# Halves only for rows 4 to 7 of each late group, six rows by halves in the next stage, splits, gates and one convolution step moved

## The chip, the cores and the metric

One core of one Trainium2 chip runs the whole program. The metric is the device time of one execution in microseconds (us), the median over several runs. The profile is of one further execution.

## The reference

Two transformer-like blocks of depth 2, one after the other, over 512 tokens of width 1024 (the first block also has 256 context tokens). The change lies in the second block and in the last group of the first. Cut to that, in float32:

```python
def swiglu_2(h, w_gate, w_up, w_down):
    return (silu(h @ w_gate) * (h @ w_up)) @ w_down          # 1024 -> 2816 -> 1024

for l in range(2):
    hdn = swiglu_2(rms_norm(x, norm_pre[l, 0]), ffn1...)      # stages a0, a1
    x = x + 0.5 * rms_norm(hdn, norm_post[l, 0])
    h = rms_norm(x, norm_pre[l, 1])
    if l == 0: mix = concat(moba_attention(...), lru(...) * gelu(...)) @ ab_w_out   # in0, out0
    else:                                                      # in1, out1
        gate_b, gate_c, xt = split(h @ c_w_in)
        mix = (gate_b * causal_conv3(gate_c * xt)) @ c_w_out
    x = x + rms_norm(mix, norm_post[l, 1])
    hdn = swiglu_2(rms_norm(x, norm_pre[l, 2]), ffn2...)      # stages b0, b1
    x = x + 0.5 * rms_norm(hdn, norm_post[l, 2])
```

## The kernel before

**Layout.** x is kept transposed: 8 chunks of 128 channels by 512 tokens. Weights come from HBM as panels of 128 x 2048 (8 chunks of input by 256 outputs, so two output rows of 128), 1 MB each, through two raw buffers. SyncE issues the load of panel n when panel n - 2 is split. A panel is split into a high and a low part: ScalarE copies it to WH (`ac_split`), VectorE subtracts to WL (`ve_split`), which waits for the copy. A product takes three matmuls (high x high, high x low, low x high). WH and WL have four slots, so a panel can be split once the fourth panel before it has been used. `SPLITS` says beside which panel each split is done; at late groups the splits of the next stage's first three panels are listed apart as `late`.

**Order of stages.** ff1.down2 | a0.up0, down0, up1, down1, up2, down2 | in0, attention | out0 | b0.up0 ... b0.down2 | a1 ... | in1 | out1 | b1 ... b1.down2 | end. The five down2 groups have inner size 6 chunks, the two out groups 8. These seven are the late groups, computed by `te_late`; what follows each of the first six (a0.up0, in0, b0.up0, a1.up0, in1, b1.up0) begins in `te_wide`.

**A late group** makes 8 result rows (m = 0 to 7). Before, all eight are made for tokens 0 to 255 (h = 0), then all eight for 256 to 511 (h = 1). Each result goes on by halves: VectorE adds it to Y or X (`result`, lines 2386, 2203; in the out groups ScalarE copies it, 2773), ScalarE squares it (2228), VectorE sums the squares over m into SS (2235). `te_part` turns SS into sums per token (535), ScalarE takes the square root (2217), VectorE the reciprocal (2222), `te_spread` transposes it over the partitions (546).

**The boundary.** With the root known, VectorE makes each chunk c of the new x: `start` (2365), `x` (2371; in ff1's boundary only 2355), ScalarE its high part XH (2338), VectorE its low part XL (2347); ScalarE and VectorE also square and sum the new x for the stage's own norm. `ac_boundary` and `ve_boundary` write this order out by hand, with the late splits in it. Chunks (c, 0) for c = 0 to 5 are made between the results (m, 1) for m = 2 to 7.

**The wide start.** `te_wide` takes the next stage's rows 0 to 3 over k = 0 to 7 as the chunks come, first for h = 0, then for h = 1; rows 4 and on are made whole. The stage's own root is taken by halves too. It is applied to results, not to x: RN (ScalarE, line 2275, shown as YS) is the root over all tokens, and VectorE multiplies each result by it. Eight PSUM banks are handed round: `place(m)` gives bank m for m < 4, then 4, 7, and from m = 6 on m % 2. `wait_bank` makes TensorE wait for the last reader of a bank.

**Up stages.** Even rows are gates, odd rows ups. VectorE: `gated(c)` = gate row x RN (2453), ScalarE: silu, VectorE: x RN (2483), x up row (2487, "hidden", which frees the up row's bank), ScalarE: HH, VectorE: HL. The first two chunks are done together (`first_two`).

**Convolution.** in1 has 24 rows; from row 16 on VectorE does per row: u (2538), product with the gate (2561), y = tap 0 (2563, TENSOR_SCALAR), two more taps (2566), product (2569), and the low part of the chunk (2555) after ScalarE's high part (2550).

Of the kernel before, what the change touches and what calls it, by code (L numbers as in the profile page):

```python
# [126 lines left out]
TOKEN_HALVES = [slice(0, SEQ // 2), slice(SEQ // 2, SEQ)]  # L127
# [4 lines left out]
def place(m):  # L132

    return {4: 4, 5: 7}.get(m, m if m < 4 else m % 2)
# [41 lines left out]
def program(nc, xT, cvec, cols, panels, ada_panels, w_four, lru_gates, mats, rope1, rope2, dft_x, dft_c, masks,  # L176
# [168 lines left out]
    def emit(te, ac, ve, gp, sp):  # L345
# [119 lines left out]
        def te_wide(name, stage, n, XH, XL, evac, before, beside=None):  # L465

            p0 = FIRST[name]
            for h, cols in enumerate(TOKEN_HALVES):
                for k in range(NC):
                    if h == 0 and k == 2:  # L470
                        te_part(before, 1)
                    if h == 0 and k == 4:
                        te_spread(before, 1)
                    if h == 1 and k == 1:
                        te_part(stage, 0)
                    if h == 1 and k == 4:
                        te_spread(stage, 0, 1)
                    te.wait_ge(*V[(stage, "XL", k, h)])
                    for m in range(4):
                        if h == 0 and k == 0:  # L480
                            te.wait_ge(*L[p0 + m // 2])
                            wait_bank(m)
                        t = te_product(m, slot_of(p0 + m // 2), m % 2, k, XH, XL, cols, NC - 1)
                        if h == 1 and k == NC - 1:
                            B.up(t, (name, m))
                            if m % 2:
                                B.mark(("panel", p0 + m // 2))
                            evac(m, place(m))
            te_part(stage, 1)
            for m in range(4, 2 * n):  # L490
                te.wait_ge(*L[p0 + m // 2])
                if beside:
                    beside(m)
                wait_bank(place(m))
                for k in range(NC):
                    t = te_product(place(m), slot_of(p0 + m // 2), m % 2, k, XH, XL, slice(0, SEQ), NC - 1)
                B.up(t, (name, m))
                if m == 4:
                    te_spread(stage, 1, 1)
                if m % 2:  # L500
                    B.mark(("panel", p0 + m // 2))
                evac(m, place(m))
            if beside:
                beside(2 * n)

        def late_bank(m, h):

            return (2, 3, 4)[(m + 1) % 3] if h else place(m)

        def te_late(name, nk, XH, XL, ready, evac, before):  # L510

            p0 = FIRST[name]
            for h, cols in enumerate(TOKEN_HALVES):
                for m in range(NC):
                    if h == 1 and m == 2:
                        te_part(before, 0)
                    if h == 1 and m == 3:
                        te_spread(before, 0)
                    te.wait_ge(*L[p0 + m // 2])
                    to = late_bank(m, h)  # L520
                    wait_bank(to)
                    for k in range(nk):
                        if h == 0 and m == 0:
                            ready(k)
                        t = te_product(to, slot_of(p0 + m // 2), m % 2, k, XH, XL, cols, nk - 1)
                    B.up(t, (name, m, h))
                    if h == 1 and m % 2:
                        B.mark(("panel", p0 + m // 2))
                    evac(m, h, to)

        def te_part(name, h):
            te.wait_ge(*V[(name, "SS", h)])
            wait_bank(5)
            for j in (2 * h, 2 * h + 1):
                t = te.matmul(PS[:, 5, j:j + 1], SS[:, j * P:(j + 1) * P], one[:], start=True, stop=True)
            T.up(t, (name, "part", h))
            bank(5, A, name, "root", h)

        def te_spread(name, h, pre=0):

            to = 6 if pre else 6 + h
            if not (pre and h):
                wait_bank(to)
            te.wait_ge(*V[(name, "inv", h)])
            for j in (2 * h, 2 * h + 1):
                t = te.transpose(PS[:, to, j * P:(j + 1) * P], RC[:, j:j + 1].broadcast_to([P, P]), EYE)
            T.up(t, (name, "bc", h))
            if not pre:
                bank(to, V, "rooted", name, h)
            elif h:  # L550
                bank(to, A, name, "RS")
# [1648 lines left out]
        def ve_last_result(m, h):  # L2200
            cols, down = TOKEN_HALVES[h], "ff1.down2"
# [12 lines left out]

        def ac_half_root(name, h):
            ac.wait_ge(*T[(name, "part", h)])
            A.up(ac.activation(RC[:, 2 * h:2 * h + 2], PS[:, 5, 2 * h:2 * h + 2], ACT.Sqrt, bias=eps[:], scale=1.0 / D),
                 (name, "root", h))

        def ve_half_inverse(name, h):  # L2220
            ve.wait_ge(*A[(name, "root", h)])
            V.up(ve.reciprocal(RC[:, 2 * h:2 * h + 2], RC[:, 2 * h:2 * h + 2]), (name, "inv", h))

        def ac_half_square(name, m, h, src):
            cols = TOKEN_HALVES[h]
            if m >= 3:
                ac.wait_ge(*V[(name, "added", m - 2, h)])
            A.up(ac.activation((SQ[m % 2] if m else SS)[:, cols], src[:, cols], ACT.Square), (name, "square", m, h))

        def ve_half_sum(name, m, h):  # L2230
            cols = TOKEN_HALVES[h]
            ve.wait_ge(*A[(name, "square", m, h)])
            if m > 1:
                ve.wait_ge(*V[(name, "added", m - 1, h)])
# [3 lines left out]
        def ac_boundary(before, producer, result, stage, high, store=None):  # L2238

            late = SPLITS["late", FIRST[producer]]  # L2240

            def chunk(c, h):
# [3 lines left out]
                else:  # L2246
                    high(c, h)
                    ac_half_square(stage, c, h, X[:, c, :])

            for m in range(NC):  # L2250
                if m % 2 == 0:
# [856 lines left out]
```

## Time and profile before

| | us |
|---|---|
| median of 3 runs | 3903.14 (3898.26 to 3911.97) |
| profiled execution | 3898.4 |
| its span | 3897.1 |
| TensorE busy | 3699.9 (95%) |
| VectorE busy | 1835.7 (47%) |
| ScalarE busy | 1193.6 (31%) |

Mean granted TensorE clock: 0.968 of full speed. A row of a timeline is: start, duration, engine, line, operation, output <- inputs, shapes, count, and in brackets the idle time before it and what ended it. Operations of one engine overlap by some 0.08 us, so a queue without waits advances by a little less than the durations. Back-to-back matmuls overlap too: the distance of their starts is what counts, not their duration. Panels in the code are numbered; the lines of a helper stand for all its callers.

### The profile page before, as it was taken

Reading aid. Unit: us, or ns where it says so; the run is one execution under the profiler, and the core shown is the slowest. Engines: PE = TensorE matmul, PEld = TensorE weight load, DVE = VectorE, ACT = ScalarE, POOL = GpSimd, SP = SyncE. Lnnn points to the kernel's source line nnn. Section 1 sums busy time; section 2 is a strip of 40 time slices with the busy share of each in tenths; the row PEclk is TensorE's granted clock in tenths of the full one; section 3 lists DMA queues with packets and bytes.
Section 4 is the critical chain, followed back from the end, with each engine's and each line's share of the span. In section 5 each row is a group of like instructions: output and inputs, shape, how many; then the busy total and the mean of one; then the engine's idle time right before and its main releaser. Section 6 shows DMA issues by size and latency. Waiting matters only on the chain.

```text
span 3897.1 us, 50698 instructions
## 1 busy us (share of the span) xinstructions
PE 3699.9 (95%) x21622; PEld 3099.5 (80%) x21622; DVE 1835.7 (47%) x2667; ACT 1193.6 (31%) x1684; POOL 144.5 (4%) x122
## 2 busy tenths in 40 slices
PE   7989889999999888999999999799999999999998
PEld 5866778888887567888888887588888888888887
DVE  4125654222253375433554467664446444566445
ACT  3125243111132253322432233442224223324222
POOL 0000310000000011000000002000000000000000
PEclk9999799999999987999999999899999999999999
DMA  6414201111121100222322222122222222312221
GB/s 259 162 61 174 78 33 66 65 61 62 62 76 65 61 2 33 93 95 95 114 101 97 97 88 76 44 87 98 97 87 98 98 97 87 108 65 99 97 97 65
DMA packets 49358, 341.30 MB, mean 88 GB/s; under 512 B 5568, under 2 KB 7776, under 8 KB 9456
## 3 DMA queue, kind: packets, MB, share of 16 engines
q1 hardware_dynamic: 41616, 301.09, 21.5%
q0 software_dynamic: 5216, 34.88, 2.3%
q8 instruction: 173, 2.83, 0.3%
q10 hardware_dynamic: 2304, 2.10, 0.2%
q14 instruction: 49, 0.40, 0.0%
HBM read 335.95 MB, written 2.10 MB: 87 GB/s over the span
## 4 chain that ended last, share of the span: by engine, by line
PE 84%; DVE 7%; ACT 3%; issue 3%; DMA 1%; POOL 1%; DVEq 0%; SPq 0%; ACTq 0%; POOLq 0%
PE PS L428 48%; PE PS L461 18%; PE PS L430 7%; PE PS L1189 2%; PE PS L1205 1%; DVE WL L405 1%; PE PS L1244 1%; ACT WH L400 1%; PE PS L1777 1%; DVE nmax_a L1339 1%; PE PS L1486 1%; PE PS L741 1%; PE PS L1219 1%; PE PS L811 1%; DMA ada_start<-in_ada_panels 0%
## 5 line engine op out<-in xcount | busy, mean ns | idle before, releaser
L405 DVE TENSOR_TENSOR WL<-raw,WH 128x2048 fp32r<-128x2048 f32 x260 | 595.2, 2291 | 298.7 <-ACT WH L400 298.7
L400 ACT ACTIVATE WH<-raw 128x2048 fp32r<-128x2048 f32 x260 | 494.9, 1906 | 543.8 <-PE PS L428 346.6
L428 PE MATMUL PS<-XH_ff,WH 128*128 128x512 f32 x640 | 249.7, 390 | 0.7 <-DVE GA_ff L2161 0.7
L428 PE MATMUL PS<-XH_ff,WL 128*128 128x512 f32 x640 | 249.6, 390 | 0.0
L428 PE MATMUL PS<-XL_ff,WH 128*128 128x512 f32 x640 | 249.6, 390 | 0.0
L2180 DVE TENSOR_TENSOR GA_ff<-PS,GA_ff 128x512 f32<-128x512 f32 (+1 forms) x63 | 36.0, 599 | 319.6 <-PE PS L430 212.2
L428 PE MATMUL PS<-XH_a,WH 128*128 128x512 f32 x448 | 174.3, 389 | 0.0
L428 PE MATMUL PS<-XL_a,WH 128*128 128x512 f32 x448 | 174.3, 389 | 0.0
L428 PE MATMUL PS<-XH_a,WL 128*128 128x512 f32 x448 | 174.3, 389 | 0.0
L428 PE MATMUL PS<-XH_b,WH 128*128 128x512 f32 x448 | 174.3, 389 | 0.0
L428 PE MATMUL PS<-XL_b,WH 128*128 128x512 f32 x448 | 174.3, 389 | 0.0
L428 PE MATMUL PS<-XH_b,WL 128*128 128x512 f32 x448 | 174.3, 389 | 0.0
L461 PE MATMUL PS<-XHq,WH 128*128 128x512 f32 (+1 forms) x416 | 155.5, 374 | 2.8 <-DVE U2b L2538 1.8
L461 PE MATMUL PS<-XHq,WL 128*128 128x512 f32 (+1 forms) x416 | 149.8, 360 | 0.0
L461 PE MATMUL PS<-XLq,WH 128*128 128x512 f32 (+1 forms) x416 | 149.6, 360 | 0.0
L428 PEld LDWEIGHTS PS<-XH_ff,WH 128*128 128x128 f32 x640 | 119.9, 187 | 26.6 <-DVE WL L405 1.1
L428 PEld LDWEIGHTS PS<-XH_ff,WL 128*128 128x128 f32 x640 | 119.9, 187 | 25.7
L428 PEld LDWEIGHTS PS<-XL_ff,WH 128*128 128x128 f32 x640 | 119.9, 187 | 25.4
L2038 DVE SCALAR_TENSOR_TENSOR X<-PS,mod,X 128x512 f32<-128x512 f32 x88 | 54.5, 650 | 167.5 <-PE PS L430 113.2
L461 PE MATMUL PS<-XH_a,WH 128*128 128x512 f32 (+1 forms) x320 | 114.8, 359 | 7.4 <-DVE RS L2453 6.8
L461 PE MATMUL PS<-XH_b,WH 128*128 128x512 f32 (+1 forms) x320 | 113.4, 354 | 6.8 <-DVE RS L2453 6.8
L2136 ACT ACTIVATE HH_ff<-GA_ff 128x768 fp32r<-128x768 f32 (+1 forms) x44 | 32.5, 740 | 283.2 <-DVE GA_ff L2180 281.1
(454 smaller groups left out, 9188.7 us busy)
## 6 DMA issues: line engine op xcount, KB each, us to landing
raw<-in_panels SPq DMA_DIRECT2D x260, 1024.0 KB, 4.8
ada_at<-in_ada_panels SPq DMA_DIRECT2D x24, 1024.0 KB, 4.8
ada_win<-in_ada_panels POOLq DMA_DIRECT2D x18, 1024.0 KB, 5.1
ada_start<-in_ada_panels POOLq DMA_DIRECT2D x6, 1024.0 KB, 18.1
FX<-in_dft_x POOLq DMA_DIRECT2D x2, 2048.0 KB, 8.4
X<-in_xT SPq DMA_DIRECT2D x4, 768.0 KB, 11.3
out<-X ACTq DMA_DIRECT2D x16, 128.0 KB, 1.8
rope<-in_rope POOLq DMA_DIRECT2D x2, 768.0 KB, 10.6
```

The source lines that it names most:

```text
L400: H.up(ac.activation(WH[s].rearrange("p k n -> p (k n)"), raw[:, n % 2, :], ACT.Copy), n)
L405: L.up(ve.tensor_tensor(WL[s].rearrange("p k n -> p (k n)"), raw[:, n % 2, :], WH[s].bitcast(F32).rearrange("p k n -> p (k n)"), ALU.subtr ...
L428: t = te.matmul(PS[:, j, :], lhsT, x[:, k, 0:SEQ], start=st, stop=end)
L430: t = te.matmul(PS[:, 2 + j, 0:CTX], lhsT, x[:, k, SEQ:TOK], start=st, stop=end)
L461: t = te.matmul(PS[:, to, cols], w[s][:, k, j * P:(j + 1) * P], x(k)[:, cols], start=k == 0 and q == 0, stop=k == last and q == 2)
L741: t = te.matmul(PS[:, at + j, :], lhsT, x[:, k, 0:SEQ], start=st, stop=end)
L811: t = te.matmul(PS[g, 4 + m % 2, 0:2 * P], cv[:, k, :], ring[:, k, :], start=k < 4, stop=k >= 4, skip_group_check=True)
L1189: m = te.matmul(PS[:, 2 * h + a // BANK, 0:min(BANK, nk - a)], Q(c, h, q0), K(c, h, k0 + a, min(BANK, nk - a)), start=True, stop=True)
L1205: m = te.transpose(to, b["PB"][h][:, kt * P:(kt + 1) * P], EYE)
L1219: te.matmul(PS[r, to, 2 * P:4 * P], cv[:, k, :], b["at_ada"][g % 2][:, k, :], start=k < 4, stop=k >= 4, skip_group_check=True)
L1244: te.matmul(PS[rows(h), to, 0:P], Vt(c, h, k0 // P + kt), b["PT"][g % 2][h][:, kt * P:(kt + 1) * P], start=kt == 0, stop=kt == nk // P - 1 ...
L2038: t = ve.scalar_tensor_tensor(X[:, m, a:b], PS[:, 2 * q + j, 0:b - a], mod[:, l, m + g_col, q:q + 1], X[:, m, a:b], ALU.mult, ALU.add)
```

## The change

In the late groups rows 0 to 3 are made whole (all 512 tokens; of rows 0 and 1 the last k comes after all others), then rows 4 to 7 for h = 0, then rows 4 to 7 for h = 1. `te_part` and `te_spread` of the first half stand before rows 5 and 6 of h = 1, where they stood before rows 2 and 3. In the wide start rows 0 to 5 go by halves: rows 0 to 3 over k for h = 0, rows 4 and 5 for h = 0, then all six over k for h = 1; the stage's own root is one step over all tokens, its sum before k = 7. Row 6 goes to bank 5. In the boundaries the two first late splits stand beside rows 4 and 6 of h = 0, the third behind the first chunk; only chunks (0, 0) and (1, 0) are made before the group ends, and the stage's entering split comes ahead of its root. In up0 `gated(2)` comes right behind `first_two`. In in1 tap 0 moves to ScalarE (`ac_tap`), and the low part of chunk c - 1 moves between the product with the gate and the taps of chunk c. Both halves' root is spread into bank 6. The core of the diff (names such as TOKEN_HALVES become PARTS, with PARTS[2] = PARTS[WHOLE] all tokens):

```diff
+def late_bank(m, h):
+    return m if h == WHOLE else ((4, 7, 0, 1), (2, 3, 4, 7))[h][m - 4]
+def early_part(m, h):
+    return WHOLE if m < 4 else h
 def place(m):
-    return {4: 4, 5: 7}.get(m, m if m < 4 else m % 2)
+    return {4: 4, 5: 7, 6: 5}.get(m, m if m < 4 else m % 2)
...
         def te_wide(name, stage, n, XH, XL, evac, before, beside=None):
+            for k in range(NC):
+                if k == 3:
+                    te_part(before, 1, 5)
+                if k == NC - 1:
+                    te_spread(before, 1)
+                te.wait_ge(*V[(stage, "XL", k, 0)])
+                for m in range(4):
+                    if k == 0:
+                        opened(m)
+                    te_product(place(m), slot_of(p0 + m // 2), m % 2, k, XH, XL, PARTS[0], NC - 1)
+            for m in (4, 5):
+                opened(m)
+                for k in range(NC):
+                    te_product(place(m), slot_of(p0 + m // 2), m % 2, k, XH, XL, PARTS[0], NC - 1)
+            for k in range(NC):
+                if k == NC - 1:
+                    te_part(stage, WHOLE, 6)
+                te.wait_ge(*V[(stage, "XL", k, 1)])
+                for m in range(6):
+                    t = te_product(place(m), slot_of(p0 + m // 2), m % 2, k, XH, XL, PARTS[1], NC - 1)
+                    if k == NC - 1:
+                        closed(t, m)
+            te_spread(stage, WHOLE)
+            for m in range(6, 2 * n):
...
         def te_late(name, nk, XH, XL, ready, evac, before):
+            for m in (0, 1):
+                products(m, WHOLE, range(nk - 1))
+            for m in (0, 1):
+                products(m, WHOLE, [nk - 1])
+            for m in (2, 3):
+                products(m, WHOLE, range(nk))
+            for m in range(4, NC):
+                products(m, 0, range(nk))
+            for m in range(4, NC):
+                if m == 5:
+                    te_part(before, 0, 5)
+                if m == 6:
+                    te_spread(before, 0)
+                products(m, 1, range(nk))
...
         def ac_boundary(before, producer, result, stage, high, store=None):
+            for m in range(4):
+                own(m)
+                result(m, WHOLE)
+            for m in range(4, NC):
+                own(m)
+                result(m, 0)
+                if late and m in (4, 6):
+                    ac_split(late[m // 2 - 2])
+            for m in range(4, NC):
+                result(m, 1)
+                if m == 5:
+                    ac_half_root(before, 0)
+                if m == 6:
+                    chunk(0, 0)
+                    if late:
+                        ac_split(late[2])
+            for c in range(1, NC):
+                chunk(c, 0)
+                if c == 3:
+                    ac_half_root(before, 1)
+            for c in range(NC):
+                chunk(c, 1)
+            if not store:
+                for q in entering(stage):
+                    ac_split(q)
+                ac_half_root(stage, WHOLE)
...
         def ve_boundary(before, producer, result, stage, low, start, x):
+            for m in range(4):
+                own(m)
+                result(m, WHOLE)
+                if m >= 2:
+                    ve_half_sum(before, m - 1, WHOLE)
+            for m in range(4, NC):
+                own(m)
                 result(m, 0)
+                ve_half_sum(before, m - 1, early_part(m - 1, 0))
+                if late and m in (4, 6):
+                    ve_split(late[m // 2 - 2])
             ve_half_sum(before, 7, 0)
+            for m in range(4, NC):
                 result(m, 1)
+                if m > 4:
                     ve_half_sum(before, m - 1, 1)
+                if m == 5:
                     ve_half_inverse(before, 0)
+                if m == 6:
                     ve.wait_ge(*T[(before, "bc", 0)])
+                if m >= 6:
+                    chunk(m - 6, 0)
             ve_half_sum(before, 7, 1)
+            for c in range(2, NC):
+                chunk(c, 0)
+                if c == 4:
+                    ve_half_inverse(before, 1)
+            low(7, 0)
             if late:
                 ve_split(late[2])
             ve.wait_ge(*T[(before, "bc", 1)])
             for c in range(NC):
                 chunk(c, 1)
+            low(7, 1)
             if late:
+                ve_half_sum(stage, 7, WHOLE)
                 for q in entering(stage):
                     ve_split(q)
+                ve_half_inverse(stage, WHOLE)
...
                         if m == 0:
                             first_two()
+                            gated(2)
...
+        def ac_tap(c):
+            ac.wait_ge(*V[("in1", "gated", c)])
+            if c >= 2:
+                ac.wait_ge(*V[("in1", "conv", c - 2)])
+            A.up(ac.activation(b["y"][c % 2][:], b["U"][c + 2 * NC], ACT.Identity, scale=col("c_conv", c + 2 * NC)),
...
-            V.up(ve.tensor_tensor(cx, cx, U[c + NC], ALU.mult))
-            ve.wait_ge(*V.now())
-            V.up(ve.tensor_scalar(y[:], cx, col("c_conv", c + 2 * NC), None, ALU.mult))
+            V.up(ve.tensor_tensor(cx, cx, U[c + NC], ALU.mult), (name, "gated", c))
+            if c:
+                ve_half_conv(c - 1)
+            ve.wait_ge(*A[(name, "tap", c)])
```

## Rows read from the trace of the kernel before

**Rows 1.** page, parts 1 and 4: busy shares of the engines, chain by engine
```profile
PE 3699.9 (95%) x21622; PEld 3099.5 (80%) x21622; DVE 1835.7 (47%) x2667; ACT 1193.6 (31%) x1684; POOL 144.5 (4%) x122
...
PE 84%; DVE 7%; ACT 3%; issue 3%; DMA 1%; POOL 1%; DVEq 0%; SPq 0%; ACTq 0%; POOLq 0%
```

**Rows 2.** waits of TensorE, 1897 to 3897.1: us in total, times, longest
```profile
PE PS L461 <- DVE RS L2453: 13.7, 4, 3.4
PE PS L535 <- DVE SS L2235: 10.8, 5, 2.4
PE PS L461 <- DVE XLr L2555: 4.9, 2, 4.1
```

**Rows 3.** timeline of TensorE; a window (length, TensorE busy and count, other engines)
```profile
3883.99 0.28 PE L461 MATMUL PS<-HL_b,WH 128*128 128x256 f32 x1
3884.11 0.28 PE L461 MATMUL PS<-HH_b,WL 128*128 128x256 f32 x1
...
3350.00:3440.00 90.00, 90.00 (x399) 74.55 (x398) 48.92 (x52) 20.83 (x15) 0.00 (x0) 1.00 0.32 115
```

**Rows 4.** timeline, boundary b0 to a1, first root: all engines
```profile
2923.78 0.42 DVE L2386 TENSOR_TENSOR Y_b<-PS,Y_b 128x256 f32<-128x256 f32 x1 [1.73 <-PE PS L461]
...
2924.24 0.42 ACT L2228 ACTIVATE SQ<-Y_b 128x256 f32<-128x256 f32 x1 [1.74 <-DVE Y_b L2386]
2924.67 1.28 ACT L2217 ACT_TABLE_LOAD   x1
2925.97 0.26 ACT L2217 ACTIVATE RC<-PS,eps 128x2 f32<-128x2 f32 x1
2926.13 1.91 ACT L400 ACTIVATE WH<-raw 128x2048 fp32r<-128x2048 f32 x1
...
2926.58 0.40 PE L546 MATMUL PS<-M,RC 128*128 128x128 f32 x2 [0.25 <-DVE RC L2222]
```

**Rows 5.** timeline, same boundary: a split, one chunk on VectorE, TensorE's wait
```profile
2936.69 2.29 DVE L405 TENSOR_TENSOR WL<-raw,WH 128x2048 fp32r<-128x2048 f32 x1
...
2941.81 0.47 DVE L2365 SCALAR_TENSOR_TENSOR YS<-Y_b,C,PS 128x256 f32<-128x256 f32 x1
2942.31 0.42 DVE L2371 TENSOR_TENSOR X<-X,YS 128x256 f32<-128x256 f32 x1
2942.65 0.48 DVE L2347 SCALAR_TENSOR_TENSOR XL_a<-X,C,XH_a 128x256 fp32r<-128x256 f32 x1
...
2943.86 0.38 PE L535 MATMUL PS<-one,SS 128*128 128x1 f32 x2 [2.38 <-DVE SS L2235]
```

**Rows 6.** timeline, stage a1.up0, rows 6 to 9; then landing of panels
```profile
2973.26 0.60 ACT L2275 ACTIVATE YS<-PS 128x512 f32<-128x512 f32 x1 [3.74 <-PE PS L546]
...
2992.15 0.68 DVE L2453 TENSOR_TENSOR RS<-PS,YS 128x512 f32<-128x512 f32 x1
...
2992.98 0.49 PE L461 MATMUL PS<-XH_a,WH 128*128 128x512 f32 x1 [3.42 <-DVE RS L2453]
...
2994.68 0.69 DVE L2487 TENSOR_TENSOR RS<-PS,RS 128x512 f32<-128x512 f32 x1 [0.45 <-DVE RS L2483]
...
raw<-in_panels SPq DMA_DIRECT2D x4, 1024.0 KB, 4.9
```

**Rows 7.** timeline, convolution of in1 and start of out1
```profile
3440.63 2.29 DVE L405 TENSOR_TENSOR WL<-raw,WH 128x2048 fp32r<-128x2048 f32 x1 [1.91 <-ACT WH L400]
...
3466.16 0.58 PE L461 MATMUL PS<-XHr,WH 128*128 128x256 f32 x1 [4.12 <-DVE XLr L2555]
```

**Rows 8.** groups of VectorE after the last product, 3884.3 to 3897.1
```profile
L2365 DVE SCALAR_TENSOR_TENSOR YS<-Y_b,C,PS 128x256 f32<-128x256 f32 x11 | 5.2, 472 | 0.0
```

**Rows 9.** windows as in rows 3; third from last is PEclk, the granted clock
```profile
2944.00:2949.50 5.50, 5.50 (x35) 5.50 (x36) 5.43 (x12) 1.82 (x5) 0.00 (x0) 0.69 0.01 3
2993.00:2997.00 4.00, 4.00 (x11) 3.15 (x12) 2.08 (x3) 2.10 (x3) 0.00 (x0) 0.57 0.83 268
3464.30:3471.20 6.90, 5.04 (x23) 4.97 (x24) 4.76 (x5) 3.09 (x4) 0.00 (x0) 0.51 0.01 2
```

More of the change, by code:

```diff
@@ L467, in te_wide, with opened, closed @@
             p0 = FIRST[name]
[L468 to L490, printed above, removed]
+            def opened(m):
                 te.wait_ge(*L[p0 + m // 2])
-                if beside:
-                    beside(m)
                 wait_bank(place(m))
-                for k in range(NC):
-                    t = te_product(place(m), slot_of(p0 + m // 2), m % 2, k, XH, XL, slice(0, SEQ), NC - 1)
+            def closed(t, m):
                 B.up(t, (name, m))
-                if m == 4:
-                    te_spread(stage, 1, 1)
                 if m % 2:
@@ L503, in te_wide, with products @@
             if beside:
                 beside(2 * n)
-        def late_bank(m, h):
-            return (2, 3, 4)[(m + 1) % 3] if h else place(m)
         def te_late(name, nk, XH, XL, ready, evac, before):
             p0 = FIRST[name]
[L513 to L518, printed above, removed]
-                    te.wait_ge(*L[p0 + m // 2])
[L520 to L525, printed above, removed]
+            def products(m, h, ks):
+                if ks[0] == 0:
+                    te.wait_ge(*L[p0 + m // 2])
+                    wait_bank(late_bank(m, h))
+                for k in ks:
+                    if m == 0:
+                        ready(k)
+                    t = te_product(late_bank(m, h), slot_of(p0 + m // 2), m % 2, k, XH, XL, PARTS[h], nk - 1)
+                if ks[-1] == nk - 1:
@@ L534, in te_part @@
-            for j in (2 * h, 2 * h + 1):
-                t = te.matmul(PS[:, 5, j:j + 1], SS[:, j * P:(j + 1) * P], one[:], start=True, stop=True)
+            wait_bank(to)
+            for j in quarters(h):
+                t = te.matmul(PS[:, to, j:j + 1], SS[:, j * P:(j + 1) * P], one[:], start=True, stop=True)
             T.up(t, (name, "part", h))
[L537 to L543, printed above, removed]
+            bank(to, A, name, "root", h)
@@ L2279, in ve_boundary, with own @@
             late = SPLITS["late", FIRST[producer]]
+            def own(m):
+                if m % 2 == 0:
+                    for q in SPLITS[FIRST[producer] + m // 2]:
+                        ve_split(q)
             def chunk(c, h):
```

141 lines of the change are left out of this document (59 added, 82 removed).

## The prediction

> **What bounds the kernel now.** I read the page first. TensorE is busy 95% of the span and holds 84% of the chain that ended last [rows 1]. So only two things can move the time: TensorE's own work, and the places where it stands. The chain also shows VectorE at 7% and ScalarE at 3%: the waits that count end there. I then asked what TensorE waited for in the second half, where all edits lie [rows 2]. The reader is to see short lists of equal stalls: four for a scaled row of an up stage (VectorE line 2453), five for a sum of squares (2235), two for low halves after the convolution (2555). They sit at the seven boundaries, where a late group (down2 or out) hands over to the next stage, and in rows 6 to 9 of the four up0 stages. Last I read the time of single operations around one boundary (b0 to a1) and asked, in the new order, what each engine's queue holds ahead of each step. Below, t is the time since a group's first matmul.
>
> **TensorE's own work.** A 256-column matmul starts 0.12 us after the last one, a 512-column one 90.0/399 = 0.226 us [rows 3]; single starts give 0.2267, which I use. Joining two halves saves 0.24 - 0.2267 = 0.013 us. Rows 0 to 3 joined: 4 x 6 x 3 = 72 matmuls in each of five down2 groups, 96 in each of two out groups, 552 in all: -7.3. Rows 4 and 5 of six wide starts now go by halves: 6 x 48 = 288: +3.8. Together -3.5. A stage's own root is now taken once for 512 tokens, not twice: one step of sums (about 0.5) and one of transposes (0.4 [rows 4]) less, -0.9 at each of six boundaries.
> A rule that would say otherwise: the Trainium skill, TensorE: Matmul & The Clock Gate, section "Back-to-back issue gap", gives 81 ns at 128 columns and 131 ns at 512 for sustained streams. Read linearly (98 ns at 256, an estimate), it would save 65 ns for each joined pair and make the -3.5 a -17. The rows have the two durations themselves, so it gets no chance.
>
> **The first wait inside a down2 group (new).** Whole rows 0 to 3 end at t = 72 x 0.2267 = 16.3. Half rows take 18 x 0.12 = 2.16, so first halves of rows 4 to 7 end at 18.5, 20.6, 22.8, 25.0, row 4's second half at 27.1. There TensorE now meets te_part, which needs the sum over row 7's first half. VectorE and ScalarE meanwhile do two late panels, and each split waits for the other engine. After result 4 (18.5 to 18.9) ScalarE squares (0.42) and splits (1.90) until 21.2; VectorE, which stands meanwhile, splits (2.29) until 23.5; results 5 and 6 with a sum until 24.6; ScalarE squares until 25.0 and splits until 26.8; VectorE splits until 29.1; result 7, sums 6 and 7 with the square between them take 1.3: 30.5 [rows 4, 5]. TensorE waits 3.4. Four groups have late panels (ff1, a0, b0, a1): +13.6. The out groups have rows of 2.88, and sum 7 comes some 0.3 before TensorE; b1.down2 has no late panels: 0.
>
> **The second wait (new).** te_spread now stands right behind row 5's second half, while ScalarE's root stands behind row 5's result. Now there is a half row of cover between them. The path is in the trace: result at 2923.78, square, table load 1.28, Sqrt, reciprocal, transposes at 2926.58 [rows 4], 2.8 long, so TensorE stands 2.7 in the five down2 groups in place of 0.4: 5 x 2.3 = +11.5. In out0 the table load is there too (2.6), in out1 it is not (1.3): +3.9.
> Here too a page gives another price: by the Trainium skill, ScalarE: Activation LUTs, section "What ACT_TABLE_LOAD costs", a switch takes 1.28 us and 1.38 of drain, 2.66. The row agrees with the first part; the Sqrt starts 1.30 after the load, so it shows no drain. By the page six groups would lose 8.3 more.
>
> **Entry into the wide start.** Only two chunks of the first half are begun before the group ends, not six. After row 7 VectorE does a result, a sum, then start, x and low of chunks 0 and 1: 0.34 + 0.34 + 0.50 + 0.34 + 0.48 = 2.0 [rows 5] before TensorE has XL 0; XL 1 costs 0.5 more (ScalarE's last split), the root 0.35. That is 2.9 where 3.2 are lost now (0.5 for a panel, 2.4 for the sum [rows 5], handovers). Later chunks come every 1.25 against TensorE's 12 x 0.12 = 1.44, and the second half has 5.8 of cover from rows 4 and 5; VectorE ends its sums some 7 before te_part asks. So at three boundaries -0.3 each, at ff1 to a0 0 (1.8, since its chunks have no start, against 1.8 now), at out0 and out1 +1.4 each: +1.9. The waits for the last HL in a group's first row go (k = 5 comes after 30 matmuls): -0.5 x 5, and -1.2 for panels in ff1.down2: -3.7.
>
> **Up0 stages.** Now row 8 waits for bank 0, which gated(3) frees [rows 6]; TensorE stands 3.4. RN is ready at 2973.86, and bank 0 is free 19.0 after it. In the new order row 8 finds bank 0 free early, but row 9 needs bank 1, which row 7 held, until hidden(3) has read it. The new gated(2) saves VectorE 1.4 before its third split (its own 0.7 and the silu it now waits for), of which 0.7 is lost again since that panel lands only 4.9 after its issue: hidden(3) ends 2995.37 - 2973.86 - 0.7 = 20.8 after RN, or 20.5 without the gap of 0.45 before it. TensorE begins row 6 0.85 before RN and is at row 9 after 3 x 5.44, 15.5. It waits 5.1 in place of 19.0 - 15.5 = 3.5: +1.6 x 4 = +6.4.
>
> **Convolution and out1.** TENSOR_SCALAR (0.49) leaves VectorE, but low(c - 1) moves to where it hides the tap (0.7 on ScalarE), and so leaves the place where it covered ScalarE's next split: the 1.9 idle before VectorE's split [rows 7] becomes 2.5. A pair of chunks keeps its 13.7: 0. The gain is in the order of out1's k = 7: two rows' other products run before it. The waits 0.7 and 4.1 [rows 2, 7] with handovers 5.3 go, and with them the half clock of 3464.3 to 3471.2 (0.51 [rows 9]): 1.9 of it TensorE stood, of the other 5.0 half is lost, 2.5. Together -7.8.
>
> **Tail.** VectorE has 11 chunks left after the last product now [rows 8], 15 then, at 0.50 + 0.34 = 0.85 each [rows 5]: +3.4.
>
> **Clock.** Behind the 3.4 stall TensorE shows a stretch at 1.2 of 2.4 GHz, 11 matmuls in 4.0 us, PEclk 0.57, 1.6 lost; behind the boundary's 2.4 it does too (0.69 over 5.5 us, 1.7) [rows 9]. Now one lies at each of four boundaries (ff1, b0 and the two a). The new waits 3.4 and 2.7 lie 2.2 apart: one to three stretches each, I take 1.5 in four groups, and one in out0 and the end: 8 - 4 = 4 x 1.6 = +6.4 (bounds 0 and +16).
>
> **Sum.** -3.5 - 5.4 + 13.6 + 11.5 + 3.9 + 1.9 - 3.7 + 6.4 - 7.8 + 3.4 + 6.4 = +26.7. The profiled execution took 3898.4 with a span of 3897.1; the median shown is 3903.1. I add 27 to the median: 3930. Its own range: clock bounds, waits each 0.5 off: +15 to +38.
>
> **Rivals.**
> (a) The first wait is not there, because the splits run ahead of my order: it needs sum 7 at 27.1 instead of 30.5. Then -13.6 and a stretch in each of four groups at half weight, -3.2: +10, 3913, no change. For it: ScalarE is 31% busy; against: its queue order puts each split behind a square. 0.16.
> (b) Faster: TensorE finds sums and roots ready, so both waits go with their half-clock stretches: 26.7 - 13.6 - 15.4 - 12.8 = -15, 3888. Decides if root and reciprocal of the first half are done by row 5's end, t = 29.3; by my path they come at 35.8. For it: joined rows take VectorE and ScalarE fewer operations than two halves (TensorE gives them 16.3 for four rows); against: the root is behind row 5's own result. 0.08.
> (c) Worse: three stretches per group, and late starts push row 9 further: above +38, 3941 and more. 0.09.
> (d) Only a little slower, +12 to +15: 0.05. The forecast itself: 0.62.
> 0.3% (11.7 us) is about what a measurement of this kernel can tell from no change. Slower 0.62 + 0.09 + 0.05 = 0.76, same 0.16, faster 0.08. The range 3909 to 3942 leaves out (b) and the top of (c).
>
> **What would show it.** In the changed kernel TensorE waits for line 2235's successor some 3.4 in four down2 groups, before the transposes 2.7 in five; row 9 of up0 waits for hidden, 5; out1 shows no wait for XLr over 1; the time from the last product to the end grows from 12.9 [rows 3, 8] to about 16. If the sums are ready at t = 27, I am wrong by (a); if TensorE's waits at the boundaries sum to less than now, by (b).

## The result, and the profile after

The changed kernel takes 3954.0 us (median of 4 runs, 3945.16 to 3964.56), the kernel before 3904.1 in the same comparison: 1.0128 times as long, 95% interval 1.0097 to 1.0158, 50 us more. The forecast was slower by 27, range 3909 to 3942. The direction held; the size was off by nearly half, and the time lies above the range.

The page of the changed kernel: span, engines, chain by engine.

```profile
span 3943.9 us, 49912 instructions
...
PE 3705.9 (94%) x21358; PEld 3091.1 (78%) x21358; DVE 1826.4 (46%) x2570; ACT 1191.4 (30%) x1602; POOL 144.3 (4%) x122
...
PE 84%; DVE 7%; ACT 4%; issue 3%; DMA 1%; POOL 1%; SPq 0%; DVEq 0%; ACTq 0%; POOLq 0%
```

Against [rows 1], TensorE is busy for 6 us more in a span that is 47 longer; its share of the chain is the same 84%, and ScalarE's goes from 3% to 4%. So most of the loss is standing time, not added work. The waits of TensorE over the second half (total, times, longest), to be read against [rows 2]:

```profile
PE PS L472 <- DVE RS L2530: 20.8, 4, 6.2
PE PS L573 <- DVE RC L2252: 18.0, 7, 2.9
PE PS L564 <- DVE SS L2265: 15.4, 5, 3.5
...
PE PS L573 <- DVE X L2412: 4.6, 1, 4.6
...
PE PS L2634 <- DVE lru_x L2698: 3.1, 1, 3.1
...
PE PS L472 <- DVE XLr L2604: 1.3, 1, 1.3
```

The reader is to see four things. The row for the up stages (line 2530, the product with the up row, "hidden") has replaced 2453, with 20.8 for 13.7. The row for the transposes (573 for the reciprocal 2252) was a short one before (2.0 in six places) and is now 18.0, once in each of the seven late groups. The sums of squares (564 for 2265) take 15.4 for 10.8. And a gate product of in0 (2634) waits where none did.

To compare stages I use the stretch from the first product of ff1.down2 to the end of the span: 1999.5 before, 2046.6 after (+47.1). Its start lies between 1891.8 and 1906.9 in the profiles of all kernels here, though nothing ahead of it was edited in any of them, so a profile's span compares two of these kernels less well than its stretch does. The stages, from first product to first product (in the new order the wait at a stage's entry comes ahead of its first product, so it counts in the late group; in the old order it came behind and counts in the next stage):

| stage | before | after |
|---|---|---|
| ff1.down2 | 37.7 | 47.6 |
| a0.down2, b0.down2, a1.down2, each | 36.3 | 45.9 to 46.3 |
| out0 / out1 | 46.8 / 55.7 | 50.1 / 48.8 |
| a0 / b0 / a1 / b1, up0 to the last down2 | 338.4 / 335.0 / 340.0 / 334.9 | 337.2 / 339.7 / 340.4 / 338.8 |
| in0 / in1 | 209.6 / 143.5 | 211.8 / 139.9 |
| b1.down2 to the end | 49.1 | 54.1 |

**The first wait.** The timeline of the boundary from b0 to a1, where [rows 4, 5] were taken in the old order:

```profile
2951.12 2.29 DVE L416 TENSOR_TENSOR WL<-raw,WH 128x2048 fp32r<-128x2048 f32 x1 [1.69 <-ACT WH L411]
...
2954.78 1.90 ACT L411 ACTIVATE WH<-raw 128x2048 fp32r<-128x2048 f32 x1
...
2956.70 2.29 DVE L416 TENSOR_TENSOR WL<-raw,WH 128x2048 fp32r<-128x2048 f32 x1 [1.95 <-ACT WH L411]
...
2959.81 0.43 DVE L2265 TENSOR_TENSOR SS<-SS,SQ 128x256 f32<-128x256 f32 x1
...
2960.29 0.27 PE L564 MATMUL PS<-one,SS 128*128 128x1 f32 x1 [3.29 <-DVE SS L2265]
```

TensorE has ended row 4's second half and asks for the sum at 2956.85. VectorE splits from 2951.12 and, after standing 1.95 for ScalarE's copy (2954.78), again from 2956.70 to 2958.99; the results and sums behind it end with sum 7 at 2960.24. TensorE goes on at 2960.29. Here and below a wait is counted from TensorE's last start plus one spacing, which is a little more than the idle time in brackets: it stood 3.44 (3.69 in ff1, 3.44 in a0 and a1).

**The second wait**, in the same group:

```profile
2963.82 0.42 DVE L2427 TENSOR_TENSOR Y_b<-PS,Y_b 128x256 f32<-128x256 f32 x1 [3.25 <-PE PS L472]
...
2964.28 0.42 ACT L2258 ACTIVATE SQ<-Y_b 128x256 f32<-128x256 f32 x1 [3.25 <-DVE Y_b L2427]
2964.71 1.28 ACT L2247 ACT_TABLE_LOAD   x1
2966.00 0.26 ACT L2247 ACTIVATE RC<-PS,eps 128x2 f32<-128x2 f32 x1
2966.30 0.17 DVE L2252 RECIPROCAL RC<-RC 128x2 f32<-128x2 f32 x1 [1.73 <-ACT RC L2247]
...
2966.61 0.45 PE L573 MATMUL PS<-M,RC 128*128 128x128 f32 x1 [2.83 <-DVE RC L2252]
```

Result, square, table load, Sqrt, reciprocal, transposes, one behind the other: 2963.82 to 2966.61 is 2.8, the length that the prediction took from [rows 4]. TensorE stood 3.13 here (3.19, 3.12, 3.13, 2.99 in the other down2 groups), 2.77 in out0 and 1.35 in out1, where there is no table load.

**Row 9 of up0**, here in b0:

```profile
2648.81 0.69 DVE L2530 TENSOR_TENSOR RS<-PS,RS 128x512 f32<-128x512 f32 x1
...
2649.65 0.77 PE L472 MATMUL PS<-XH_b,WH 128*128 128x512 f32 x1 [4.87 <-DVE RS L2530]
```

TensorE starts row 9 when VectorE's product with row 7 has ended: 5.04, 5.03, 6.34 and 5.08 in the four stages, for 3.58 before at row 8.

### The profile page after: what moved, and what is told of

Read it like the earlier page. It is cut to its first block, busy times and chain, and to the rows that moved or that the text cites. A ratio compares the mean times of both kernels' runs of the same rounds, so it can differ in the third digit from the quotient of the medians.

```text
span 3943.9 us, 49912 instructions
## 1 busy us (share of the span) xinstructions
PE 3705.9 (94%) x21358; PEld 3091.1 (78%) x21358; DVE 1826.4 (46%) x2570; ACT 1191.4 (30%) x1602; POOL 144.3 (4%) x122
## 4 chain that ended last, share of the span: by engine, by line
PE 84%; DVE 7%; ACT 4%; issue 3%; DMA 1%; POOL 1%; SPq 0%; DVEq 0%; ACTq 0%; POOLq 0%
PE PS L439 47%; PE PS L472 18%; PE PS L441 7%; PE PS L1216 2%; ACT WH L411 1%; PE PS L1232 1%; PE PS L1271 1%; DVE nmax_a L1366 1%; PE PS L1513 1%; DVE WL L416 1%; PE PS L838 1%; PE PS L1804 1%; PE PS L768 1%; DMA raw<-in_panels 1%; PE PS L1246 1%
## 5 line engine op out<-in xcount | busy, mean ns | idle before, releaser
L472 PE MATMUL PS<-XH_a,WH 128*128 128x256 f32 (+1 forms) x352 | 119.9, 341 | 15.1 <-DVE RS L2530 11.1
L472 PE MATMUL PS<-XH_b,WH 128*128 128x256 f32 (+1 forms) x352 | 119.5, 340 | 12.3 <-DVE RS L2530 9.8
L439 PE MATMUL PS<-HH_ff,WH 128*128 128x512 f32 x304 | 118.6, 390 | 0.0
```

The costliest lines, as they stand in the source:

```text
L439: t = te.matmul(PS[:, j, :], lhsT, x[:, k, 0:SEQ], start=st, stop=end)
L472: t = te.matmul(PS[:, to, cols], w[s][:, k, j * P:(j + 1) * P], x(k)[:, cols], start=k == 0 and q == 0, stop=k == last and q == 2)
```

## The experiments

Each has its time against the kernel before, and the stretch, to be held against 1999.5 (before) and 2046.6 (changed). The code is cut to what moves; ScalarE's and VectorE's lists are edited alike. The ratio comes from several executions, the stretch and the waits from one profiled execution each. How far a stretch can stray by itself is seen in in0's attention, from the stage's last product to out0's first, which no edit touches: it takes 74.96 with a granted clock of 0.89 in the first experiment's profile and 78.42 at 0.76 in that of the chunks a row earlier.

### Splits earlier

```diff
 for m in range(4): ...                     # rows 0 to 3, whole
+    if late and m == 2: split(late[0])
 for m in range(4, NC): ...                 # rows 4 to 7, first half
-    if late and m in (4, 6): split(late[m // 2 - 2])
+    if late and m == 4: split(late[1])
```

> The changed kernel with the two first late splits beside row 2 (whole) and row 4 (first half) instead of rows 4 and 6 of the first half. Theory (the first wait is the queue of splits on VectorE and ScalarE): sum 7 of the first half is then behind one split, not two, and is ready before TensorE asks; the first wait of 3.4 to 3.7 in four groups falls to under 0.5, the second wait stays at 3.1; the time goes down by 14 for the waits and 1.5 to 6 for half-clock stretches behind them, so 16 to 20 below the changed kernel. Rival (the panel or its slot is not there that early, so the split waits and holds up results 3 and 4 behind it): the first wait stays over 2 and the time falls by less than 6.

Measured: 1.005 of the kernel before (1.0024 to 1.0077), stretch 2019.6, 27.0 less than the changed kernel. VectorE around b0's late group, and TensorE's sums:

```profile
2928.16 2.29 DVE L416 TENSOR_TENSOR WL<-raw,WH 128x2048 fp32r<-128x2048 f32 x1 [1.91 <-ACT WH L411]
...
2934.28 2.29 DVE L416 TENSOR_TENSOR WL<-raw,WH 128x2048 fp32r<-128x2048 f32 x1 [1.69 <-ACT WH L411]
...
2938.72 0.42 DVE L2265 TENSOR_TENSOR SS<-SS,SQ 128x256 f32<-128x256 f32 x1 [0.15 <-ACT SQ L2258]
...
2939.64 0.16 PE L564 MATMUL PS<-one,SS 128*128 128x1 f32 x1
```

The two splits (2.29 each) end at 2930.45 and 2936.57, and the last sum starts at 2938.72; when TensorE comes to its sums at 2939.64 it need not wait. The first wait is gone in three groups; ff1 keeps 2.2. The second is unchanged (2.99 to 3.19). The waits give 12 of the 27. Where matmul starts lie twice as far apart as at full clock I count half-clock stretches (outside the attention): 15 that lose 23.2 in the changed kernel, 8 that lose 12.5 here. Of the rest 1.2 lies in the attention. So the theory holds for the waits, and it had put too little on the clock. Why ff1 keeps its wait is read from the trace: VectorE has one more split to do there, a panel of the group itself, 12.5 after the group's start:

```profile
1906.40 2.29 DVE L416 TENSOR_TENSOR WL<-raw,WH 128x2048 fp32r<-128x2048 f32 x1 [3.27 <-ACT WH L411]
```

The two late splits follow 17.9 and 24.2 after the group's start, in a0's group 15.6 and 21.8. No run tried this alone.

### Root ahead of result 5

```diff
 for m in range(4, NC):                      # second half; ScalarE, and VectorE's inverse alike
-    if m == 5: ac_half_root(before, 0)      # behind result 5
+    if m == 4: ac_half_root(before, 0)      # ahead of it
```

> The changed kernel with the first half's square root (ScalarE) and reciprocal (VectorE) ahead of result 5 instead of behind it. Theory (the second wait is queue order alone: the root stands behind row 5's own result): TensorE's wait before the transposes, 3.0 to 3.2 in five down2 groups, 2.8 in out0 and 1.35 in out1, falls to under 0.6 each; the first wait stays at 3.4 to 3.7; time 17 to 19 lower for the waits, and with part of the half-clock stretches up to 25 lower. Rival (the chain from the sums to the transposes is itself longer than row 5's 2.2): some 1 to 2 remain in each group and the gain is under 12.

Measured: 1.007 (1.0047 to 1.0093), stretch 2022.9, 23.6 less. ScalarE, VectorE, TensorE in the same group:

```profile
2953.41 1.28 ACT L2247 ACT_TABLE_LOAD   x1
2954.71 0.26 ACT L2247 ACTIVATE RC<-PS,eps 128x2 f32<-128x2 f32 x1
2955.00 0.17 DVE L2252 RECIPROCAL RC<-RC 128x2 f32<-128x2 f32 x1 [2.06 <-ACT RC L2247]
...
2956.49 0.41 PE L573 MATMUL PS<-M,RC 128*128 128x128 f32 x1
```

The reciprocal starts at 2955.00, while TensorE is still in row 5; the transposes have no wait above 0.45 in any of the seven groups. The first wait stays at 3.44 (3.69 in ff1). The waits are 19 less, as expected. The chain itself was short enough for one half row: the queue made the second wait, and the rival fell.

### Other banks for rows 9 and 10

```diff
+def up_place(m):                            # in the up0 stages only
+    return {9: 3, 10: 2}.get(m, place(m))
```

> The changed kernel with rows 9 and 10 of each up0 stage in PSUM banks 3 and 2, which VectorE has read early, instead of banks 1 and 0. Theory (row 9 waits for its bank alone, VectorE's backlog is worked off later): the four waits of 5.0 to 6.3 for the product with the up row go to under 0.5 and no other takes their place; the time is 20 to 28 lower (21.5 of waits, up to 1.6 of half clock for each). Rival (VectorE is late for more than the bank, so TensorE stands at row 11 or 12 for a panel's low part or another bank): the waits move two or three rows on and at least half of the 21.5 stays.

Measured: 1.003 (1.0012 to 1.0048), stretch 2018.0, 28.5 less. The waits of TensorE now begin with these rows:

```profile
PE PS L579 <- DVE RC L2258: 18.0, 7, 2.9
PE PS L570 <- DVE SS L2271: 15.4, 5, 3.5
```

The row for "hidden" (four times, 20.8) is not in the list and none has come in its place: the up0 stages to the next late group take 330.4 to 332.1. So TensorE needed nothing but the bank: VectorE's backlog is worked off later, and the rival fell.

### Third gate back

```diff
                         first_two()
-                        gated(2)
```

> The changed kernel without the early third gate in up0 (it comes after the split again, as before). Theory of the prediction (the early gate takes 1.4 off VectorE's list ahead of its third split, half of it lost to a late panel): row 9's wait grows from 5.0 to some 5.7 in each up0 stage, 3 in all. Rival (that split waits for its panel either way): wait and time as in the changed kernel within 1. Second rival (the whole 1.4 counts): 6.4 each, 5.6 in all.

Measured: 1.0108 (1.0075 to 1.014), stretch 2046.9. TensorE's wait for "hidden":

```profile
PE PS L472 <- DVE RS L2528: 23.1, 4, 6.3
```

Three of the four waits go from 5.0 to 5.76 (a1's from 6.34 to 6.47): +2.3 in all where 3 was expected. The early gate is worth 0.7 in three stages, as the prediction's step had it, and 0.1 in a1. In the whole time it can't be seen: the stretch is 0.3 longer, with 13 half-clock stretches for 15.

### The three edits together

> The changed kernel with all three edits of the first runs: splits beside rows 2 and 4, root ahead of result 5, rows 9 and 10 of up0 in other banks. From the start of ff1.down2 to the end the changed kernel takes 2046.6, and alone they took 27.0, 23.6 and 28.5 off. Theory (three separate queues, the gains add up): 1965 to 1970 for that stretch, which is 30 to 35 under the kernel before (1999.5), and a time of 3865 to 3880. Rival (the stalls hide one another: with TensorE earlier, VectorE is late for the chunks instead): entry waits grow from 2.3 to over 4 and the gains add to under 65, stretch 1980 or more.

Measured: 0.9939 of the kernel before (0.9918 to 0.996), stretch 1971.1. The single gains add up to 79.1, together they are 75.5. The median of 3884.5 lies above the 3865 to 3880 expected; the gain itself is there. The late group of b0, in the columns of [rows 3]:

```profile
2924.00:2936.00 12.00, 11.75 (x99) 11.58 (x98) 7.02 (x16) 4.05 (x8) 0.00 (x0) 1.00 0.25 93
```

PEclk is 1.00, where the changed kernel shows 0.59 behind its second wait (below); one half-clock stretch is left in all (1.2). The stretch ends 1 above the 1965 to 1970 expected. The entry waits are as they were (2.26 in three groups), so the rival fell.

### The old kernel with other banks

```diff
+def up_place(m):                            # kernel before, up0 stages only
+    return {8: 2, 9: 3}.get(m, place(m))
```

> The kernel before with one edit: rows 8 and 9 of each up0 stage go to PSUM banks 2 and 3 instead of 0 and 1. Theory (the wait of row 8 is for the bank alone, in the old order too): the four waits of 3.4 go and with them four half-clock stretches of 1.6, so 14 to 21 less than the kernel before, 0.4 to 0.5%. Rival (VectorE is late, the wait moves to row 10 or 11): under 7 less.

Measured: 0.9934 (0.9914 to 0.9954), stretch 1976.8, 22.6 less than the kernel before. The wait of [rows 6] is gone in all four stages and nothing follows it. The gain is a little above the 14 to 21 expected: four waits of 3.58 went and six half-clock stretches of ten, two of them at boundaries where the wait of 2.5 still stands. The bank costs time in either order (28.5 in the new one), so this gain is none of the change's own.

### Chunks a row earlier

```diff
-    if m == 6: ve.wait_ge(*T[(before, "bc", 0)])
-    if m >= 6: chunk(m - 6, 0)
+    if m == 5: ve.wait_ge(*T[(before, "bc", 0)])
+    if m >= 5: chunk(m - 5, 0)
```

> The kernel with the three edits and a fourth: chunks (0, 0), (1, 0), (2, 0) are made behind results 5, 6 and 7 of the second half, one row earlier than in the change. Theory (the wait at the entry of the wide start, 1.9 to 2.3 in four boundaries and 1.2 in two, is that only two chunks are begun before the group ends): those waits fall to under 0.7 each, 7 to 9 less, and up to 4 less of half clock; 1955 to 1962 from the start of ff1.down2. Rival (row 7's result, queued behind the chunk, then comes later, and the second half's sum with it): a wait of 1 to 3 comes up before the second half's sums and the gain is under 4.

Measured: 0.9909 (0.9875 to 0.9943), 3861.2 us, stretch 1964.7. TensorE's waits:

```profile
PE PS L570 <- DVE SS L2271: 4.0, 2, 2.0
PE PS L579 <- DVE X L2422: 3.7, 1, 3.7
PE PS L2644 <- DVE lru_x L2708: 3.1, 1, 3.1
...
PE PS L477 <- DVE XLq L2398: 1.4, 4, 0.5
...
PE PS L477 <- DVE XL_a L2398: 1.0, 3, 0.5
```

The entry waits (XLq, XL_a) fall from 2.1 to 0.5 at the longest. The three late groups with 36.9 take 34.8 each. The stretch shrinks by 6.4 to 1964.7, short of the 1955 to 1962 expected, since in0 grew from 210.2 to 213.7: the wait at its gate product is the same 3.1, but a half-clock stretch now lies behind it, which makes the way from the gate product to the stage's last product 1.6 longer; 1.1 more lies in the attention, and 0.7 ahead of the gate product. The rival's wait ahead of the second half's sums did not come (the 4.0 for SS were there with three edits). In the times this edit can't be told from none: the intervals of the two kernels overlap.

### The tap back on VectorE

```diff
-ve_half_conv(c - 1); ve.wait_ge(*A[(name, "tap", c)])
+V.up(ve.tensor_scalar(y[:], cx, col("c_conv", c + 2 * NC), None, ALU.mult))   # and half_conv(c - 1) last
```

> The changed kernel with the convolution of in1 as before: tap 0 on VectorE, the low part of chunk c - 1 behind chunk c. Theory of the prediction (the tap moves a queue but not its length; the gain in out1 comes from its order): in1 (139.9) and out1 (48.8) stay within 1 each. Rival (the tap is what shortened them): together 3 or more longer, with the wait for a convolution chunk in out1 up from 1.5 to 3 or more.

Measured: 1.0132 (1.0089 to 1.0174), stretch 2049.7. in1 is unchanged at 139.9, out1 goes from 48.8 to 53.6:

```profile
PE PS L472 <- DVE XLr L2598: 4.2, 2, 3.8
```

The wait for the last convolution chunk is 3.8 for 1.3, and half clock lies behind it. So the rival held, in out1: in the new order the tap's move is worth 4.8 there. In the whole time (1.0132 for 1.0128) it can't be seen.

### The tap alone, in the old kernel

```diff
-V.up(ve.tensor_scalar(y[:], cx, col("c_conv", c + 2 * NC), None, ALU.mult))
+ve_half_conv(c - 1); ve.wait_ge(*A[(name, "tap", c)])
```

> The kernel before with the convolution edit alone (tap 0 on ScalarE, low part of chunk c - 1 between product and taps). In the changed kernel undoing it cost 4.8 in out1. Theory (each of the last two chunks leaves VectorE sooner by the tap and by the low part that no longer waits): out1's waits of 1.0 and 4.3 fall together by 2 to 4 and out1 from 55.7 to 51 to 54, the rest unchanged. Rival (in the old order the first rows need chunks 5 to 7 at once, so the split between them decides): out1 55 or more.

Measured: 0.9995 (0.9973 to 1.0017), stretch 1999.3, out1 55.6 for 55.7.

```profile
PE PS L461 <- DVE XLr L2561: 5.0, 2, 3.2
```

Counted from start to start, the two waits are 1.9 and 3.4 in place of 1.0 and 4.3: the same 5.3, shared out otherwise. Here the rival held. Of the two orders the tap pays only in the new one, where other products of out1 run before the last chunk is needed; that this is the reason is argued from the order, not shown by a run of its own.

### The steps a half row later

```diff
-    if m == 5: te_part(before, 0, 5)
-    if m == 6: te_spread(before, 0)
+    if m == 6: te_part(before, 0, 5)
+    if m == 7: te_spread(before, 0)
```

> The changed kernel with TensorE's two steps of the first half a half row later each (sums before row 6, transposes before row 7 of the second half), nothing else moved. Theory (each wait is what lies between TensorE's arrival and a chain of fixed length, and a half row of 2.2 covers that much of it): first wait 3.4 to 1.3, second 3.1 to 0.9 in the four groups with late panels, out0 from 2.8 to 0, out1 to 0; the entry wait stays at 2.3; 24 to 32 less from the start of ff1.down2 to the end (2046.6). Rival (what is saved in the group is paid at the entry, since VectorE's list to the first chunks sets it): the entry wait grows by 2 or more and the gain is under 14.

Measured: 1.0012 (0.9992 to 1.0032), no difference from the kernel before that can be measured; stretch 2008.7, 37.9 less than the changed kernel.

```profile
PE PS L472 <- DVE RS L2530: 21.5, 4, 6.4
...
PE PS L564 <- DVE SS L2265: 6.8, 5, 2.0
...
PE PS L573 <- DVE RC L2252: 0.5, 2, 0.3
```

The first wait is 1.3 in three groups (1.5 in ff1), the second 0.4 or less in every group (the 0.5 above is a sum of two); the entry waits stay at 2.25, 0.3 more in front of the two b stages, so the rival fell. The gain is above the 24 to 32 expected. Half-clock stretches: 7, 12.7 lost. Two positions in TensorE's program decide four fifths of the change's loss. The second wait fell below the 0.9 expected: result 5 and its square are now done by the time that TensorE has made the sums, and what is left of the chain (table load to reciprocal, 1.8 as in the run with the early root) all but fits under row 6.

### in0's gate products a row later

```diff
-            if 8 <= m < 12:
-                c = m - 8
+            if 9 <= m < 13:
+                c = m - 9
```

> The kernel with the four edits (splits, root, banks, early chunks), and in in0 the gate products of the recurrence stand beside rows 9 to 12 instead of 8 to 11. Theory (in0's 3.2 and the about 2 behind it are cover lost when rows 4 and 5 moved ahead of the stage's root: the convolution on VectorE starts behind that root, two rows ahead of row 8 instead of three): the wait at the first gate product goes to under 0.3 and in0 shrinks from 213.7 by 4 to 7; time about 5 lower. Rival (VectorE's list is late as a whole): the wait moves to row 9's gate product and over 2 stays.

Measured, on top of the chunks a row earlier: 0.9904 (0.9881 to 0.9928), 3865.9 us, stretch 1961.1, in0 210.1 for 213.7. The first gate product:

```profile
2362.35 0.67 PE L2644 MATMUL PS<-lru_x,WG 128*128 128x512 f32 x1 [1.48 <-issue]
```

The trace names no releaser ("issue"), but the program does. Ahead of the gate product TensorE now waits for row 9's bank, bank 1, which row 7 held. VectorE reads row 7 here:

```profile
2361.57 0.68 DVE L2591 TENSOR_TENSOR U2b<-PS,YS 128x512 f32<-128x512 f32 x1
```

It ends at 2362.25, and TensorE's weight load for the gate product starts at 2362.32. So with a row more of cover (5.4) the wait falls from 3.2 to 1.6 and becomes one for a bank, as at row 9 of up0: VectorE's list is late as a whole, as the rival had it, though by less than the 2 it named. This is read from the trace; no run moved that bank. The other gains of in0 are clock: 1.6 behind the gate product and 0.5 in the attention. The kernel is not measurably better than the one without this edit; both are 0.9% faster than the kernel before.

## Why the prediction was right in direction and wrong in size

The terms of the sum, forecast and as the two traces have them (waits as above; the clock as what the half-clock stretches lose, 10 that lose 14.8 before, 15 that lose 23.2 after):

| term | forecast | measured |
|---|---|---|
| distance of starts, joined and split rows | -3.5 | -3.5 by the counts |
| fewer root steps | -5.4 | +1.8 |
| first wait | +13.6 | +14.0 |
| second wait, down2 and out | +15.4 | +17.6 |
| entry, HL and panel waits | -1.8 | -2.3 |
| row 9 of up0 | +6.4 | +7.2 |
| in1 and out1, waits only | -5.3 | -3.9 |
| tail | +3.4 | +4.0 |
| in0, gate products | 0 | +4.2 |
| clock, with out1's -2.5 | +3.9 | +8.4 |
| sum | 26.7 | 47.5 (stretch: 47.1) |

**Right.** The two new waits were put where they came up, at 3.4 and 2.7, and came to 3.44 and 3.13; undoing the split places removed the one and moving the root the other, each alone. Row 9 was put at 5.1 and stands at 5.0 in three stages; the bank was its cause. The late panel's 0.7 and the early gate's share were right too. Rivals (a) and (b) fell: the sum comes 3.4 after TensorE asks for it, and TensorE finds no root ready. The measured time lies where (c) had put its own, 3941 and more, and part of (c)'s reason came true, more half-clock stretches; three to a group there were not.

**Step that failed 1: "A stage's own root is now taken once for 512 tokens, not twice [...] -0.9 at each of six boundaries".** I took a step of sums as a fixed cost. It has none: its matmuls are as many as before. It is the term and not only its size that was wrong. The old kernel's sums of half the tokens in in0's wide start, and the product behind them:

```profile
2328.51 0.50 PE L535 MATMUL PS<-one,SS 128*128 128x1 f32 x4
2328.88 0.36 PE L461 MATMUL PS<-XHq,WH 128*128 128x256 f32 x1
```

and the changed kernel's sums of all tokens:

```profile
2362.00 0.94 PE L564 MATMUL PS<-one,SS 128*128 128x1 f32 x8
2362.80 0.36 PE L472 MATMUL PS<-XHq,WH 128*128 128x256 f32 x1
```

Four matmuls took 0.37 to the next product, eight take 0.80. Over the second half these steps take 13.8 before and 15.6 after, waits apart. Of this the stages' own roots, which the term was about, take 5.9 before and 7.0 after. The saving of 5.4 was a loss of 1.8 for all root steps: 7 of the missing 20.

**Step that failed 2: "8 - 4 = 4 x 1.6".** The clock's term counted too few stretches. Windows of the changed kernel, the first two behind second waits, the third behind row 9 of a1:

```profile
1936.00:1943.00 7.00, 6.89 (x38) 6.92 (x38) 1.21 (x3) 1.53 (x3) 0.00 (x0) 0.60 0.00 0
2966.90:2973.70 6.80, 6.80 (x38) 6.80 (x36) 1.57 (x4) 1.33 (x3) 0.00 (x0) 0.59 0.01 2
3037.00:3041.00 4.00, 3.78 (x10) 3.02 (x11) 2.20 (x3) 2.43 (x2) 0.00 (x0) 0.53 0.33 139
```

The old order's stretches at four boundaries and in out1 went, as forecast. But behind the first and the second wait lie two stretches in each of four groups, not 1.5, one of them losing 2.1 to 2.2 in ff1 and b0; one stays at an entry and one is new in in0. 15 stretches for the 13 of the forecast and 1.55 each make +8.4 for +3.9: 4.5 of the missing 20. The windows show a PEclk of 0.53 to 0.60, between 1.2 and 2.4 GHz since each holds some of both. In the experiments fewer waits mostly went with fewer stretches, but not in step: 15, 8, 11, 11, 7, 1 and 3 for the changed kernel, splits, root, banks, steps, all three, and chunks, 13 with the third gate back, whose waits are 2.3 longer. So a count from one profile is good to some two stretches or 3 us, an estimate from these counts.

**Step that failed 3: in0 has no term.** The prediction counted in0's boundary but not what lies behind its wide start. The first gate product, before and after:

```profile
2361.70 0.59 PE L2583 MATMUL PS<-lru_x,WG 128*128 128x512 f32 x1
```

```profile
2379.58 1.19 PE L2634 MATMUL PS<-lru_x,WG 128*128 128x512 f32 x1 [3.05 <-DVE lru_x L2698]
```

Before it had no wait. Now VectorE's convolution, which can start only behind the stage's root, has two rows of cover ahead of row 8, rows 4 and 5 being made before that root. It is the argument that the prediction made for row 9 of up0; it was not carried to the other stage with the same wide start. The wait is 3.2 and the half clock behind it costs 2.9 up to the stage's last product; the line of the table has 4.2 of both, the rest is in the clock's. The experiment with the gate products a row later bears this out: with 5.4 more of cover VectorE's convolution is in time, and what stays, 1.6, is the bank of row 9.

**Step that failed 4: sizes.** The second wait is 0.3 to 0.5 longer in each down2 group than 2.7, the chain and the handovers at both of its ends: +2.2. "A pair of chunks keeps its 13.7: 0" was right, in1 takes 139.9 with the tap on either engine. "The waits 0.7 and 4.1 [...] go" was not: in in1 and out1 the waits fell by 3.9 and not 5.3, since 1.5 came up at the last chunk. The prediction gave the whole gain to the order; without the tap's move out1 would have been 4.8 worse. The term for row 9 gives 5.1 each, and the step it rests on has a slip (20.8 less 0.45 is 20.4, not 20.5) that changes nothing here. Three stages show 5.0, a1 6.3, since ScalarE's copy waits 1.86 there for its panel and 0.56 in b0:

```profile
2642.48 1.92 ACT L411 ACTIVATE WH<-raw 128x2048 fp32r<-128x2048 f32 x1 [0.56 <-DMA raw<-in_panels]
```

```profile
3030.05 1.91 ACT L411 ACTIVATE WH<-raw 128x2048 fp32r<-128x2048 f32 x1 [1.86 <-DMA raw<-in_panels]
```

The tail has 15 chunks as counted:

```profile
L2406 DVE SCALAR_TENSOR_TENSOR YS<-Y_b,C,PS 128x256 f32<-128x256 f32 x15 | 7.1, 473 | 0.8 <-PE PS L573 0.8
```

and takes 16.9 from the last product to the end for 13.0, where the step gave about 16.

**What stays open.** Why a1's third panel lands 1.3 later than b0's; whether another bank for row 9 takes the last 1.6 from in0; what sets off a half-clock stretch behind one wait and not behind another of the same length. And the new order was tuned in four places, the old one in one. With its banks alone the old one takes 0.9934 of its time, the new one with all four edits 0.9909. These intervals overlap, so that the new order is better than the old is not shown.

## What to carry to other kernels

A wait that an order creates is read from the queues ahead of the producer and from the cover that the consumer's own work gives between two fixed points of it; moving two steps by a half row of cover (2.2) was worth 38 of 47 us here. Before an order is judged, move each synchronising step one place either way: the new order lost 1.3% as it stood and gains 0.9% with its splits, root, banks and chunks put right; of that, the banks alone give 0.7% in the old order. A saving on "steps" is counted in instructions, and an argument about lost cover is carried to every stage that shares the code.

## What was not expected of the hardware

The clock (2.4 GHz, or 1.2 in a stretch at half) does not follow a wait strictly: the 1.8 at a0's entry in the old kernel has a half-clock stretch behind it, the 3.0 in b1.down2 of the changed one has none (granted clock 1.00 from 3922.5 to 3926.9), and the same 3.0 in the run with the tap back has one (0.50 from 3926.3 to 3929.7). Yet taken together the stretches add much to what waits cost: with the splits moved, 10.7 of clock went beside 12 of waits, with the root moved 4.6 beside 19, with all three edits 22.0 beside 51. The table load for the root is 1.28 with the Sqrt 1.29 after its start. By the Trainium skill, ScalarE: Activation LUTs, section "What ACT_TABLE_LOAD costs", each switch to a different set costs a drain of 1.38 on top of the load. No run here shows that.
